# Projection chunk 12 computed before the attention scores of a two-block transformer kernel, instead of between the head pairs

**Profile.** How to read it: one execution, slowest core, us unless ns; L and a number is a source line. 1 busy time by engine, 2 the same in 40 slices (tenths; PEclk the granted TensorE clock), 3 DMA queues, 4 the chain that set the end, 5 groups by cost and what they waited for, 6 DMA issues and landing times.

```text
span 1288.5 us, 16591 instructions
## 1 busy us (share of the span) xinstructions
PE 1143.1 (89%) x6014; PEld 711.1 (55%) x6014; DVE 783.2 (61%) x2091; ACT 406.0 (32%) x1134; POOL 297.9 (23%) x271
## 2 busy tenths in 40 slices
PE   7999999999989998877878897888999999877897
PEld 4887889755454554433344443444887785333342
DVE  4687876989767766667677888755451506211112
ACT  2313531345423333234223355322341513000012
POOL 0000000444434354433434454443010000000000
PEclk9999999999999999999899999999999999988999
DMA  9934465899999999999999999998662577999996
GB/s 382 385 133 164 164 236 221 316 423 421 421 421 421 420 421 420 419 422 420 414 423 420 406 412 417 413 395 360 267 246 82 197 310 301 426 424 425 426 421 252
DMA packets 63841, 453.15 MB, mean 352 GB/s; under 512 B 6929, under 2 KB 7313, under 8 KB 13969
## 3 DMA queue, kind: packets, MB, share of 16 engines
q0 software_dynamic: 36864, 268.45, 50.5%
q1 hardware_dynamic: 26464, 182.26, 35.0%
q10 hardware_dynamic: 432, 1.40, 0.3%
HBM read 451.03 MB, written 1.05 MB: 351 GB/s over the span
## 4 chain that ended last, share of the span: by engine, by line
PE 49%; DMA 31%; DVE 12%; ACT 5%; issue 3%; SPq 0%; POOL 0%; DVEq 0%; ACTq 0%
DMA wring<-uv_in,arena 22%; PE bank L3096 14%; PE bank L2933 5%; DMA wring<-moe_in 4%; DVE arena L2460 4%; PE bank L3542 3%; PE bank L3558 3%; PE bank L3378 2%; PE bank L3500 2%; DMA arena<-uv_in,arena 2%; PE bank L3163 2%; PE bank L3528 2%; DMA arena<-moe_in 2%; PE bank L3057 2%; PE bank L2825 1%
## 5 line engine op out<-in xcount | busy, mean ns | idle before, releaser
L3096 PE MATMUL bank<-wring,arena 128*128 128x512 f32 x512 | 246.6, 618 | 49.1 <-ACT arena L1238 46.9
L3096 PE MATMUL bank<-arena 128*128 128x512 f32 x512 | 237.6, 608 | 33.8 <-ACT arena L1238 31.4
L958 POOL DMA_INDIRECT arena<-uv_in,arena x128 | 152.8, 1194 | 383.7 <-DVE arena L2123 229.0
L2460 DVE CUSTOM_DVE_ANT_0 arena<-wring,arena 128x1024 f32<-128x1024 f32 x128 | 156.7, 1224 | 71.1 <-DMA wring<-uv_in,arena 65.2
L2460 DVE CUSTOM_DVE_ANT_0 arena<-arena 128x1024 f32<-128x1024 f32 x128 | 156.9, 1225 | 69.9 <-DMA arena<-uv_in,arena 67.1
L958 POOL DMA_INDIRECT wring<-uv_in,arena x128 | 137.1, 1071 | 214.7 <-PE bank L3096 204.8
L3096 PEld LDWEIGHTS bank<-arena 128*128 128x128 f32 x512 | 93.6, 192 | 150.8 <-issue 98.3
L3096 PEld LDWEIGHTS bank<-wring,arena 128*128 128x128 f32 x512 | 93.0, 196 | 149.2 <-issue 87.2
L1230 ACT ACTIVATE arena<-arena 128x2 f32<-128x2 f32 x127 | 26.0, 205 | 389.2 <-DVE arena L2460 388.4
L2933 PE MATMUL bank<-wring,arena 128*128 128x256 f32 x448 | 98.5, 379 | 0.0
L2933 PEld LDWEIGHTS bank<-wring,arena 128*128 128x128 f32 x448 | 84.4, 190 | 11.9 <-issue 0.8
(11 more groups left out here) (519 smaller groups left out, 1638.8 us busy)
## 6 DMA issues: line engine op xcount, KB each, us to landing
wring<-stream_in SPq DMA_DIRECT2D x67, 1024.0 KB, 9.1
wring<-moe_in SPq DMA_DIRECT2D x14, 2048.0 KB, 17.4
arena<-moe_in SPq DMA_DIRECT2D x12, 2048.0 KB, 18.6
arena<-moe_in SPq DMA_DIRECT2D x23, 1024.0 KB, 18.3
wring<-moe_in SPq DMA_DIRECT2D x12, 1024.0 KB, 13.5
arena<-stream_in SPq DMA_DIRECT2D x6, 1024.0 KB, 7.1
arena<-moe_in SPq DMA_DIRECT2D x7, 512.0 KB, 8.8
wring<-moe_in SPq DMA_DIRECT2D x5, 512.0 KB, 9.2
```

Of the source, the lines that this page charges most:

```text
L958: pool.indirect_dma_start(G[j], None, uv_d, src).then_inc(gathered[j], 16)
L2460: v.tensor_tensor_reduce(out=junk, in0=G[j][:, 0:D], in1=h2[:, t, :], scale=1.0, scalar=0.0, op0=ALU.mult, op1=ALU.add, accum_out=dots[:, ...
L3096: ins = mm(bank[1 + 2 * tile + c][:, :], diag[:, j, :], G[j][:, D + c * 512:D + (c + 1) * 512], start=begins and j == 0, stop=False, skip_ ...
```

**Timings so far.**

| what | before |
|---|---|
| time, median of 3 (lowest, highest) | 1290.34 us (1290.2, 1291.01) |
| the profiled execution: time, span of its trace | 1291.01 us, 1288.5 us |
| busy share of the span: TensorE, VectorE, ScalarE, GpSimd | 89%, 61%, 32%, 23% |
| chain of waits: TensorE, DMA, VectorE, ScalarE | 49%, 31%, 12%, 5% |
| TensorE busy, 985 to 998 us | 12.25 of 13 us |
| TensorE busy, 1005 to 1015 and 1015 to 1025 us | 9.69 and 9.41 of 10 us |
| DMA share, 1034 to 1048, 1048 to 1056, 1056 to 1064, 1064 to 1072 us | 0.99, 1.00, 0.13, 0.87 |
| DMA share, 1100 to 1288 us | 0.95 |

**Task.**

```python
h = rmsnorm(x, attn_norm[l])
proj = jnp.einsum('bsd,de->bse', h, w_in[l])
mq, mk, mv, gqkv, gz, ga, gb = jnp.split(proj, offsets, axis=-1)
y_a = moba_attention(to_a(mq), to_a(mk), to_a(mv)).reshape(B, S, MOBA_WIDTH)
gqkv = jax.nn.silu(causal_depthwise_conv(gqkv, conv_w[l]))
...
o_b = gated_delta_rule(gq, gk, to_b(gv), log_decay, beta)
o_b = rmsnorm(o_b, gdn_norm[l]) * jax.nn.silu(to_b(gz))
mix = jnp.concatenate([y_a, y_b], axis=-1)
x = x + jnp.einsum('bse,ed->bsd', mix, w_out[l])
h = rmsnorm(x, ffn_norm[l]).reshape(B * S, D)
y = hierarchical_moe(h, w_group[l], w_router[l], w_gate[l], w_up[l], w_down[l])
```

**Change tried.** Both halves of chunk 12 are computed before the first scores: one behind `query_keys(1)`, one behind the products with `gwT`. The first scores then wait until chunk 12 too is copied out. The halves of chunk 13 stand ahead of the transposes of the first and second pair, and none stands ahead of those of the third and fourth. ScalarE copies chunk 12 before the first exponentials and not behind the second pair's copies; the copy of chunk 13 stays behind the last pair.

```diff
--- before.py
+++ after.py
@@ -1523,7 +1523,7 @@
                 if s % 2 == 0:
                     in2_evac()
             gu_out(1)
-            while in2_at[0] < N_IN2 - 2:
+            while in2_at[0] < N_IN2 - 1:
                 in2_evac()
 
 
@@ -1553,8 +1553,6 @@
                     nc.scalar.activation(ms2, ms2, ACT.Sqrt, bias=epsc, scale=1.0 / GD).then_inc(y_root, 1)
                 moba_turned(h)
                 moba_turned(h + 1)
-                if h == 2:
-                    in2_evac()
             in2_evac()
             for g in range(4):
                 act.wait_ge(mixT_done, 4 + g + 1)
@@ -3407,10 +3405,12 @@
                 in2(1)
             solved(1)
             query_keys(1)
+            in2(1)
             pe.wait_ge(uv_out, 3)
             for h in range(GH):
                 ins = mm(bank[3][:, h * P:(h + 1) * P], gwT[:, h, :], gS[:, h, :], start=True, stop=True)
             ins.then_inc(u1_done, 1)
+            in2(1)
 
             def moba_scores(a):
                 if a >= 1:
@@ -3431,8 +3431,6 @@
                     transposes(pe, bank[5 + j], [soft[:, j, k * P:(k + 1) * P] for k in range(3)]).then_inc(moba_T, 1)
 
             def moba_outputs(a):
-                if a == 2:
-                    pe.wait_ge(in2_out, N_GDN + N_IN2 - 1)
                 pe.wait_ge(moba_T_out, 2 * a + 2)
                 for h in (2 * a, 2 * a + 1):
                     cols = slice(h * MD, (h + 1) * MD)
@@ -3443,7 +3441,7 @@
                     ins.then_inc(moba_y, 1)
 
             pe.wait_ge(pt_ready, 3)
-            pe.wait_ge(in2_out, N_GDN + N_IN2 - 2)
+            pe.wait_ge(in2_out, N_GDN + N_IN2 - 1)
             moba_scores(0)
             for h in range(GH):
                 out = bank[2][:, h * P:(h + 1) * P]
@@ -3451,9 +3449,10 @@
                 ins = mm(out, gR_of[1][:, h, :], gS[:, h, :], start=False, stop=True)
             ins.then_inc(u1_done, 1)
             PAIRS = MH // 2
-            assert 2 * N_IN2 - in2_half[0] == PAIRS
+            assert 2 * N_IN2 - in2_half[0] == 2
             for a in range(PAIRS):
-                in2(1)
+                if a < 2:
+                    in2(1)
                 moba_turns(a)
                 if a + 1 < PAIRS:
                     moba_scores(a + 1)
```

**Predicted.** The prediction took TensorE to set the pace, with expert weights unable to hide a delay. Scores 6.6 us later, less 0.6 and 0.7 at two pairs, plus 1 for the clock gave +6.3: 1296.6 us, range 1293.6 to 1299.8.

**Outcome.** Run time went up by 0.82%.

| | before | after |
|---|---|---|
| time, median | 1290.67 us | 1300.7 us |
| lowest, highest | 1290.2, 1291.29 us | 1300.1, 1303.42 us |
| ratio, with its 95% interval | | 1.0082 [1.0069, 1.0095] |
| the profiled execution: time, span | 1291.01, 1288.5 us | 1299.99, 1298.0 us |
| mean granted clock of the profiled execution | 0.981 | 0.976 |

A forecast was written before the change was run, and what follows sets the result against it.

The forecast's parts named there:

- The work ahead of the scores: Before the first scores: two halves add 7.0 us, filled waits save 1.1, chunk 12's copy adds 0.7; scores 6.6 us later.
- What the uncovered pairs give back: Third and fourth head pairs, without their halves: -0.6 us and -0.7 us; the rest of both halves becomes idle time.
- The step that failed: Right behind the stage: new idle time may bring the 0.50-clock spell sooner or make it last longer, +1 us, an estimate.
- The short spell of before: Low clock right behind the stage in the kernel before, about three microseconds at 0.50, valued at some 1.5 us.
- the reordering at full clock: Attention stage: later scores less what the third and fourth pairs give back, 6.6 - 0.6 - 0.7 = +5.3 us.
- loads of expert weights set the end: Rival in the filling experiment: later-issued expert loads and other data set the end, clock a bystander; 1300 to 1301 us.
- The way named for a faster result: Behind the stage: expert-weight transfers absorb the scores' delay and the low-clock spell disappears, about 1289 us; faster by over 0.2%: 0.05.
- the summed idleness or the work at the front alone sets the loss: Rival in the quarters experiment: summed idle time, or work ahead of the scores alone, sets the loss; 1299 to 1300 us.

**Why the prediction missed: the schedule was right, the clock was mis-sized.**

**What bounds the kernel here.** The prediction held that TensorE sets the pace and that nothing behind the stage absorbs a delay. Right: the output projection and the experts each started 9.89 us later, and sixteen added products ahead of the first scores, with nothing else changed, took the kernel from 1290.44 to 1297.09 us (ratio 1.0046 [1.0029, 1.0062]).

**The work ahead of the scores.** It said that two halves add 7.0 us, fill 1.1 us of waits and add 0.7 us of waiting for the copy of chunk 12, 6.6 in all. The first scores started 6.26 us later (1005.49 against 999.23 us). Counted from the start of the stage (which runs from the first product with `gD` to the first of the output projection) it was 6.36 us. With sixteen products that nobody reads in the same places, and no further copy to wait for, it was 5.51 us: so 7.0 us of products fill 1.5 us of waits and not 1.1, and the copy adds 0.85.

**What the uncovered pairs give back.** It said 0.6 us at the third pair and 0.7 at the fourth: the removed halves had covered the exponentials, and become idle time. The trace shows that, with the wait ahead of the third pair's transposes at 3.62 us instead of 0.59. The lateness shrank from 6.26 us at the scores to 5.77 at the third pair, 0.5 us. For the fourth pair the run whose idle time was filled shows it at full clock: counted from the start of the stage its transposes were 5.03 us late instead of 5.87 at the third pair, 0.8 us. Moving 7.0 us of work out of the dependent chain bought only 1.3 us there, because masks, maxima and exponentials on VectorE and ScalarE take as long as the half did.

**The step that failed.** The clock got +1 us as an estimate, on the ground that the low spell might come sooner or last longer. It did both: the granted clock fell to 0.50, the lower level of 1.2 GHz, right behind the idle stretch in which TensorE did 0.57 us of work in 4, and stayed there for 17.1 us instead of 3.4. The low spell took in the transposes, scores and outputs of the third and fourth pair, which TensorE, ScalarE and VectorE do in turn, so every one of them lay on the path. The idle time had been priced at little more than itself.

**The main cause, with its number.** The 10.0 us are 5.1 us of reordering and 4.9 us of the clock that its idle time takes away. With the idle time filled by seven products that nobody reads, and nothing else changed, the clock stayed at 1.00, the stage was 44.15 us long instead of 49.68 and the kernel took 1295.63 us instead of 1300.7: 5.5 us of the stage are the low clock. With the third pair alone filled the low spell was 10.2 us long and the stage 47.42 us, in between. The short spell of before, which the prediction valued at 1.5 us, had cost 0.63: the end of the stage took 4.80 us with it, and 4.17 where only sixteen products had been added ahead of the scores and the clock stayed at 1.00. Less that, the change loses 4.9 us by the clock (49.68 - 44.15 - 0.63). The other 5.1 (44.15 - 39.69 + 0.63) are the reordering at full clock, forecast as 5.3. The term sized as 1 us measured 4.9, and 1296.6 us became 1300.7, outside the range.

The Trainium skill, in "TensorE: Matmul & The Clock Gate", section "What's actually happening", says that the throttled clock is the default state and that activity releases it; the trace agrees, with 0.50 granted behind the idle stretch and 1.00 throughout once it was filled, though the release did not come soon: TensorE was busy for 12.23 of the 15 us that followed and stayed at 0.50. The same page's section "HAM oscillation — how this bites in real kernels" tells of a kernel whose waits for DMA are each followed by work that starts cold. Here the clock fell within the third pair's transposes, which took 1.07 us against 0.87 in the filled run; with only the third pair's idle time filled it fell during the fourth pair's wait, and the transposes behind that took 1.54 us.

**The rivals.** That loads of expert weights set the end falls: the filled kernel has the same order of real work and transfers as the changed one and is 5.1 us faster. The way named for a faster result, absorption of the late scores, falls with the run that added only the sixteen products ahead of the scores: its delay passed on to the output projection in full. That the summed idleness or the work at the front alone sets the loss falls with chunk 13 in quarters, one ahead of the transposes of each pair: the same work and the same front, waits of 2.03, 1.83 and 0.72 us instead of 0.30, 3.62 and 2.19, so 1.5 us less in sum, but clock 1.00, a stage of 42.71 us and 1295.23 us, 5.5 less than the changed kernel.

**What stays open.** What ended the low spell of before, and why it began although the longest wait shortly before it was 0.59 us, was not isolated; in three of the four experiments the clock stayed at 1.00 there. What a microsecond of low clock costs depends on where it falls: 0.32 us in the spells that took in the dependent steps of the pairs, 0.63 us in 3.4 (0.19) at the end of the stage. The split of the 10.0 us rests on one profiled execution of each kernel; that the filled kernel is the faster one rests on all runs: each of the changed kernel took at least 1299.99 us, each of the filled one at most 1298.94.

**What to carry to other kernels.**

Independent work between dependent steps has two uses: it hides the latency of the other engines, and it keeps TensorE's clock up. Before moving such work, price the wait that it leaves open both as idle time and as a possible stretch at half clock of everything dependent that follows, and look at the granted clock beside the wait. If there is too little cover for all the waits, spread it thin over all of them: four quarters left 1.83 and 0.72 us of waiting at the third and fourth pair, full clock, and 5.5 us less of total time than two halves ahead of two of four pairs, 1.4 of them because a whole half outlasts the first pair's exponentials and a quarter does not. Neither the filling nor the quarters win back the rest: both stay 5 us above the kernel before, where one half covers each pair.

**What the runs showed of the hardware beyond that.**

The granted clock did not return as soon as TensorE had work again: from 1025 to 1040 us TensorE was busy for 12.23 of 15 us with small dependent products and was granted 0.50 throughout. It was back at 1.00 from 1042 us. Waits of 2.03 and 1.83 us left it at 1.00, it fell in a wait of 2.50 us in one run and behind one of 3.62 in another, and before the change it fell for 3.4 us behind no wait longer than 0.59; so the length of the last wait alone doesn't tell when it falls.
